# The front of a transformer layer in groups of 1, 1, 2, 2 and 2 tiles instead of four groups of two

**Profiler page.** One profiled execution on the slowest core, in us unless ns is written; L12 is line 12 of the kernel. 1 busy time (PEld: TensorE's weight loads), 2 busy tenths in 40 slices (PEclk: granted clock), 3 DMA queues, 4 the chain that ended last, 5 costly groups with the idle time before them and its releaser, 6 DMA issues. The chain is left out here.

```text
span 3748.8 us, 32350 instructions
## 1 busy us (share of the span) xinstructions
PE 2443.9 (65%) x10344; PEld 1176.9 (31%) x10344; DVE 2231.7 (60%) x5398; ACT 659.4 (18%) x1471; POOL 1959.2 (52%) x2064
## 2 busy tenths in 40 slices
PE   8869686668877676677676776777243543543665
PEld 5644345443434343223334443223010110110111
DVE  2330899775467676855568677756577666775000
ACT  2341232231212112201122213111010001000000
POOL 0000344444556566655556566656677767776553
PEclk9879887689998787788888787888566766756777
DMA  7325898879999999999999999999999999999895
GB/s 229 114 74 183 311 329 286 302 271 379 405 404 401 389 387 395 369 406 406 407 391 402 374 406 390 387 407 396 409 409 410 406 405 401 409 401 409 301 320 204
DMA packets 427455, 1320.00 MB, mean 352 GB/s; under 512 B 54280, under 2 KB 75920, under 8 KB 425112
## 3 DMA queue, kind: packets, MB, share of 16 engines
q0 software_dynamic: 294912, 1073.87, 73.8%
q1 hardware_dynamic: 132376, 244.06, 17.9%
HBM read 1290.69 MB, written 32.60 MB: 353 GB/s over the span
## 5 line engine op out<-in xcount | busy, mean ns | idle before, releaser
L1561 DVE CUSTOM_DVE_ANT_0 u_ring<-u_ring,ps 128x1024 f32<-128x1024 f32 x1024 | 1232.5, 1218 | 525.5 <-DMA u_ring<-peer_u,idx_u 512.3
L859 POOL DMA_INDIRECT u_ring<-peer_u,idx_u x1024 | 976.9, 954 | 1039.7 <-DVE dots L1561 439.9
L1993 PE MATMUL ps<-v_ring,spread 128*32 128x512 f32 x4096 | 756.8, 876 | 942.7 <-DMA v_ring<-peer_v,idx_v 942.4
L870 POOL DMA_INDIRECT v_ring<-peer_v,idx_v x1024 | 977.7, 955 | 710.8 <-PE ps L1993 442.5
L1993 PEld LDWEIGHTS ps<-v_ring,spread 128*32 128x32 f32 x4096 | 151.8, 139 | 1368.4 <-issue 1366.6
L1739 PE MATMUL ps<-front 128*128 128x512 f32 x1024 | 454.4, 601 | 2.2 <-ACT front L1107 2.2
L1739 PEld LDWEIGHTS ps<-front 128*128 128x128 f32 x1024 | 193.8, 193 | 265.9 <-issue 265.8
L1935 PE MATMUL ps<-front 128*128 128x512 f32 x512 | 232.5, 612 | 9.0 <-DVE front L1477 9.0
L1858 PE MATMUL ps<-front 128*128 128x256 f32 x768 | 197.3, 415 | 5.7 <-DVE a_max L1343 4.2
L1858 PEld LDWEIGHTS ps<-front 128*128 128x128 f32 x768 | 156.6, 210 | 60.7 <-issue 37.4
L1935 PEld LDWEIGHTS ps<-front 128*128 128x128 f32 x512 | 99.0, 197 | 146.1 <-issue 146.1
(11 more groups left out here) (232 smaller groups left out, 2638.1 us busy)
## 6 DMA issues: line engine op xcount, KB each, us to landing
front<-w_in SPq DMA_DIRECT2D x76, 1024.0 KB, 11.6
front<-w_out SPq DMA_DIRECT2D x32, 1024.0 KB, 12.0
front<-peer_w_query SPq DMA_DIRECT2D x32, 1024.0 KB, 11.7
u_ring<-peer_u,idx_u POOLq DMA_INDIRECT x1024, 9.2
v_ring<-peer_v,idx_v POOLq DMA_INDIRECT x1024, 9.2
front<-c_bias_all SPq DMA_DIRECT2D x32, 320.0 KB, 6.3
front<-x SPq DMA_DIRECT2D x16, 512.0 KB, 6.7
front<-cs_rows SPq DMA_DIRECT2D x8, 1024.0 KB, 8.1
```

Source lines behind the costliest of these rows:

```text
L859: nc.gpsimd.indirect_dma_start(k.u_ring[:, n % RU, :], None, io["peer_u"][0], bass.IndirectOffsetOnAxis(ap=k.idx_u[:, t % 2, j:j + 1], axi ...
L870: nc.gpsimd.indirect_dma_start(k.v_ring[:, n % RV, :], None, io["peer_v"][0], bass.IndirectOffsetOnAxis(ap=k.idx_v[:, t % 2, token:token + ...
L1561: nc.vector.tensor_tensor_reduce(out=row, in0=row, in1=k.un_ps, scale=1.0, scalar=0.0, op0=ALU.mult, op1=ALU.add, accum_out=k.dots[:, t % ...
L1993: last = mm(k.acc_ps[32 * j:32 * j + 32, half * 512:(half + 1) * 512], centres[:, at:at + 32], k.v_ring[:, n % RV, half * 512:(half + 1) * ...
```

**Timings so far.**

- time, median of 3 (lowest, highest): 3760.76 us (3758.26, 3761.77)
- time of the profiled execution: 3750.54 us
- its span: 3748.8 us
- mean granted TensorE clock: 0.788
- first gather of `peer_u`, last: 387.6 us, 3461.7 us
- TensorE busy in the first 370 us: 303.7 us
- busy: TensorE, VectorE, ScalarE, GpSimd: 2443.9, 2231.7, 659.4, 1959.2 us
- bytes moved by DMA: 1320.00 MB, 353 GB/s over the span

**Computes.**

```python
u = rmsnorm(h, mix_norm[i])
proj = u @ w_in[i]                      # 1024 -> 768 + 2576 + 1536 columns
qkv_a, in_b, qkv_c = jnp.split(proj, [A_QKV, A_QKV + B_IN], axis=-1)
y_a = mixer_a(qkv_a, ...)               # banded attention, 2 key tiles
y_b = mixer_b(in_b, ...)                # convolution, chunked scan with a state
y_c = mixer_c(qkv_c, ...)               # banded attention, 5 key tiles, relative bias
h = h + jnp.concatenate([y_a, y_b, y_c], axis=-1) @ w_out[i]
u = rmsnorm(h, ffn_norm[i])
# expert network, per token: 8 heads, 2 key halves, top 16 of 256 pairs
q = (u @ w_query).reshape(b, s, PEER_HEADS, 2, PEER_KEY_DIM // 2)
sc = jnp.einsum("bshtd,htkd->bshtk", q, sub_keys)
# best_i, gates: 8 * 16 = 128 experts for each token
ue = jnp.take(expert_u, it, axis=0)
ve = jnp.take(expert_v, it, axis=0)
act = jax.nn.gelu(jnp.einsum("td,ted->te", xt, ue), approximate=False) * gt
h = h + jnp.einsum("te,ted->td", act, ve)
gate = jax.nn.sigmoid(rmsnorm(h, ple_norm[i]) @ ple_w_gate[i])
h = h + gate * (p[i] @ ple_w_proj[i])
```

**Patch.** The groups hold 1, 1, 2, 2 and 2 tiles (`SIZES`), so the weight blocks, the bias of mixer C, the bias of mixer A and the sub keys are loaded five times instead of four. Buffers keep the size of two tiles and a one-tile group uses the first half. The two query units of group 0 that are left over lie in slots 0 to 9 instead of 2 to 19. Group 1 (tile 1) lies in slots 10 to 82, group 2 (tiles 2 and 3) in 82 to 210, and the last two in 210 to 460 and 460 to 708, where groups 2 and 3 lay in 204 to 456 and 456 to 708. Counts that semaphores are waited for follow the group sizes through `times`, `group_of`, `lt_of`, `last_of`, `c_first` and `score_count`. The rest of the diff replaces `GT`, `t % GT` and `t // GT` in this manner on every engine.

```diff
-GT = 2
-GROUPS = TILES // GT
+SIZES = (1, 1, 2, 2, 2)
+GROUPS = len(SIZES)
+FIRST = [sum(SIZES[:g]) for g in range(GROUPS)]
+GT = max(SIZES)
...
 def tiles_of(g):
-    return range(g * GT, g * GT + GT)
+    return range(FIRST[g], FIRST[g] + SIZES[g])
+
+
+def last_of(g):
+    return FIRST[g] + SIZES[g] - 1
+
+
+def group_of(t):
+    return next(g for g in range(GROUPS) if t <= last_of(g))
+
+
+def lt_of(t):
+    return t - FIRST[group_of(t)]
+
+
+def times(g, lt):
+
+    return sum(size > lt for size in SIZES[:g + 1])
 
 
 def c_items(g, half):
 
     return [(half * 4 + i, t) for i in range(4) for t in tiles_of(g)]
+
+
+def c_first(g, half):
+
+    return C_HEADS * FIRST[g] + half * 4 * SIZES[g]
...
-FRONT_SPANS = [(22, 204), (204, 456), (456, 708)]
+FRONT_SPANS = [(10, 82), (82, 210), (210, 460), (460, 708)]
...
     late = query_steps(0, [2, 3])
     for i, step in enumerate(late):
-        put(2 + 18 * i // len(late), step)
+        put(10 * i // len(late), step)
     for g, (begin, end) in zip(range(1, GROUPS), FRONT_SPANS):
...
             g, unit, half = at
-            for lt in range(GT):
+            for lt in range(SIZES[g]):
                 if half == 0 or unit == "akv":
                     plan.take(("p", g, unit, lt), pool, 1, copies_of.get(unit, 1), hold=True)
...
     def load_x(t):
-        sp.dma_start(k.x_in[:, t % 2, :], rows(x, t)).then_inc(k.x_here[t % 2], 16)
+        lt = lt_of(t)
+        sp.dma_start(k.x_in[:, lt, :], rows(x, t)).then_inc(k.x_here[lt], 16)
...
+    def stored(g):
+
+        for lt in range(GT):
+            if times(g - 1, lt):
+                act.wait_ge(k.h_out[lt], 16 * times(g - 1, lt))
+                act.wait_ge(k.un_out[lt], 16 * times(g - 1, lt))
...
-        act_fn(raw[:, B_CONV - 1:], ps[:, 0:NG], ACT.Copy).then_inc(copied_, 1)
-        act_fn(k.xbc[:, c, :], ps[:, 0:NG], ACT.Identity, scale=k.taps[:, c, B_CONV - 1:B_CONV],
+        act_fn(raw[:, B_CONV - 1:B_CONV - 1 + n], ps[:, 0:n], ACT.Copy).then_inc(copied_, 1)
+        act_fn(k.xbc[:, c, 0:n], ps[:, 0:n], ACT.Identity, scale=k.taps[:, c, B_CONV - 1:B_CONV],
                bias=k.conv_bias[:, c:c + 1]).then_inc(copied_, 1)
```

More of the change, by code:

```diff
@@ L382, in __init__ @@
         program = whole_program(0)
-        self.sq_no = {at: n for n, at in enumerate((g, unit, lt) for g in range(GROUPS) for unit in ("akv", "aq", "ck", "cq") for lt in range(GT))}
+        self.sq_no = {at: n for n, at in enumerate((g, unit, lt) for g in range(GROUPS) for unit in ("akv", "aq", "ck", "cq") for lt in range(SIZES[g]))}
         self.pv_no = ordinals(program, "a_v", "c_v")
@@ L639, in begin @@
     def begin():
-        load_x(0)
-        load_x(1)
+        for t in tiles_of(0):
+            load_x(t)
         load_block(0)
@@ L696, in before_out @@
     def before_out(g):
-        copied(("y_t", "b", g * GT + GT - 1, 1))
-        for lt in range(GT):
-            sp.dma_start(k.h[:, lt, :], rows(x, g * GT + lt)).then_inc(k.h_in[lt], 16)
+        copied(("y_t", "b", last_of(g), 1))
+        for lt, t in enumerate(tiles_of(g)):
+            sp.dma_start(k.h[:, lt, :], rows(x, t)).then_inc(k.h_in[lt], 16)
         sp.dma_start(k.gain_row, io["ffn_norm"][0].partition_broadcast(P)).then_inc(k.row_gain_in, 16)
@@ L705, in keep_tiles @@
     def keep_tiles(g):
-        for t in tiles_of(g):
+        for lt, t in enumerate(tiles_of(g)):
             sp.wait_ge(k.un_full, t + 1)
-            sp.dma_start(rows(k.un_all, t), k.un[:, t % GT, :]).then_inc(k.un_out[t % GT], 16)
-            sp.dma_start(rows(k.stream, t), k.h[:, t % GT, :]).then_inc(k.h_out[t % GT], 16)
+            sp.dma_start(rows(k.un_all, t), k.un[:, lt, :]).then_inc(k.un_out[lt], 16)
+            sp.dma_start(rows(k.stream, t), k.h[:, lt, :]).then_inc(k.h_out[lt], 16)
         if g + 1 < GROUPS:
-            for lt in range(GT):
+            for lt in range(SIZES[g]):
                 filled(("o", g, 1, lt))
@@ L793, in sync_program @@
             g, half, n = at
-            i = half * 4 + n // GT
-            if n % GT == GT - 1 and i + 2 < C_HEADS:
+            i = half * 4 + n // SIZES[g]
+            if n % SIZES[g] == SIZES[g] - 1 and i + 2 < C_HEADS:
                 copied(step)
@@ L799, in sync_program @@
             copied(step)
-            sp.dma_start(k.cs_rows[at[0] * GT * B_HEADS:(at[0] + 1) * GT * B_HEADS, :], k.csT[:]).then_inc(k.cs_out, 16)
+            first, n = FIRST[at[0]] * B_HEADS, SIZES[at[0]] * B_HEADS
+            sp.dma_start(k.cs_rows[first:first + n, :], k.csT[0:n, :]).then_inc(k.cs_out, 16)
         elif kind == "b_seg":
             seg_rows(*at)
-        elif kind == "y_t" and at[0] == "b" and at[1] % GT == GT - 1 and at[2]:
-            before_out(at[1] // GT)
+        elif kind == "y_t" and at[0] == "b" and at[1] == last_of(group_of(at[1])) and at[2]:
+            before_out(group_of(at[1]))
         elif kind == "n2":
@@ L898, in root @@
         return act_fn(mean, mean, ACT.Sqrt, bias=k.eps[:, 0:1], scale=1.0 / width)
+    def stored(g):
[3 more added lines that the diff above has]
+                act.wait_ge(k.un_out[lt], 16 * times(g - 1, lt))
     def n1(g):
         if g:
[L903 to L907, removed]
+            stored(g)
+        for lt in range(SIZES[g]):
+            act.wait_ge(k.x_here[lt], 16 * times(g, lt))
             ins = act_fn(k.xn[:, lt, :], k.x_in[:, lt, :], ACT.Square, accum_out=k.ms[:, lt:lt + 1])
             chain.link(ins)
-        root(k.ms[:, 0:2], D).then_inc(k.n1_root, 1)
+        root(k.ms[:, 0:SIZES[g]], D).then_inc(k.n1_root, 1)
         act.wait_ge(k.n1_rs, g + 1)
-        for lt in range(GT):
+        for lt in range(SIZES[g]):
             act_fn(k.xn[:, lt, :], k.x_in[:, lt, :], ACT.Copy, scale=k.ms[:, lt:lt + 1]).then_inc(k.xn_full, 1)
@@ L1026, in dt_soft @@
         act.wait_ge(k.dt_soft, g + 1)
-        chain.link(act_fn(k.soft[:, 1, :], k.soft[:, 1, :], ACT.Exp, scale=-1.0))
-        act_fn(k.soft[:, 1, :], k.soft[:, 1, :], ACT.Ln, bias=1.0).then_inc(k.dt_exp, 1)
+        part = k.soft[:, 1, 0:SIZES[g] * B_HEADS]
+        chain.link(act_fn(part, part, ACT.Exp, scale=-1.0))
+        act_fn(part, part, ACT.Ln, bias=1.0).then_inc(k.dt_exp, 1)
     def cs(g):
         b, ps, copied_ = filled(("cs", g))
-        n = GT * B_HEADS
+        n = SIZES[g] * B_HEADS
@@ L1033, in cs @@
         if g:
             act.wait_ge(k.cs_out, 16 * g)
[L1035 to L1038, removed]
+        act_fn(k.cs[:, 0:n], ps[:, 0:n], ACT.Copy).then_inc(copied_, 1)
+        act_fn(k.csT[0:n, :], ps[0:n, P:2 * P], ACT.Copy).then_inc(copied_, 1)
@@ L1048, in y_n @@
     def y_n(g):
         copied(("c_out", g, 1))
-        copied(("a_out", g * GT + GT - 1))
+        copied(("a_out", last_of(g)))
         if g:
-            act.wait_ge(k.yn_full, 2 * GT * g)
-        parts = [y[:, lt, :] for y in (k.y_a, k.y_c) for lt in range(GT)]
+            act.wait_ge(k.yn_full, 2 * FIRST[g])
+        parts = [y[:, lt, :] for y in (k.y_a, k.y_c) for lt in range(SIZES[g])]
         for i, part in enumerate(parts):
             chain.link(act_fn(k.junk, part, ACT.Square, accum_out=k.ms[:, 2 + i:3 + i]))
-        root(k.ms[:, 2:6], 512).then_inc(k.yn_root, 1)
+        root(k.ms[:, 2:2 + 2 * SIZES[g]], 512).then_inc(k.yn_root, 1)
@@ L1110, in q_t @@
         _, ps, copied_ = filled(("q_t", t, u))
[L1111 removed]
+        act_fn(k.qT[:, lt_of(t), :], ps, ACT.Copy).then_inc(copied_, 1)
     def q_s(t, u):
         _, ps, copied_ = filled(("q_s", t, u))
[L1115 removed]
+        o, lt = (times(group_of(t), lt_of(t)) - 1) * QUERY_UNITS + u, lt_of(t)
         if o:
[L1117 to L1118 removed]
+            act.wait_ge(k.sc_out[lt], o * 16)
+        act_fn(k.sc[:, lt, :], ps, ACT.Copy).then_inc(copied_, 1)
     def g_exp(kk):
@@ L1257, in vector_program @@
     by_tile = lambda ap: ap.rearrange("p (t h) -> p t h", h=B_HEADS)
-    row_of = lambda j: k.rows[:, j:j + 1, :].broadcast_to([P, GT, B_HEADS])
+    row_of = lambda j, size: k.rows[:, j:j + 1, :].broadcast_to([P, size, B_HEADS])
     def filled(key):
@@ L1315, in head_roots @@
         dve.wait_ge(k.rooted, k.root_no["root", g, kind] + 1)
-        at, n = dict(a=(0, 20), ck=(20, 16), cq=(36, 16))[kind]
-        chain.link(nc.vector.reciprocal(k.hm[:, at:at + n], k.hm[:, at:at + n]))
-        for lt in range(GT):
+        at, n = dict(a=(0, 10), ck=(20, 8), cq=(36, 8))[kind]
+        part = k.hm[:, at:at + n * SIZES[g]]
+        chain.link(nc.vector.reciprocal(part, part))
+        for lt in range(SIZES[g]):
             if kind == "a":
@@ L1398, in dt @@
             dve.wait_ge(k.rows_in, 48)
-        tt(by_tile(k.soft[:, 0, :]), by_tile(ps[:, 0:GT * B_HEADS]), row_of(0), ALU.add).then_inc(copied_, 1)
+        n = SIZES[g] * B_HEADS
+        tt(by_tile(k.soft[:, 0, 0:n]), by_tile(ps[:, 0:n]), row_of(0, SIZES[g]), ALU.add).then_inc(copied_, 1)
     def dt_soft(g):
         copied(("dt", g))
-        chain.link(ts(k.soft[:, 2, :], k.soft[:, 0, :], 0.0, None, ALU.max))
```

(19 more changed lines are left out.)

188 lines of the change are left out of this document (98 added, 90 removed).

**Estimate beforehand.** TensorE's front work for three tiles was to bound slots 10 to 210, starving the DMA engines: 245 + 20 + 744 puts slot 210 at 1009 us against about 988, the rest unchanged, a loss of about 20 us; 3778 us, range 3705 to 3835.

**Outcome.** Change in run time: +1.4%.

The changed kernel took 3813.35 us (median of 6 runs, 3810.12 to 3817.86) against 3760.15 us for the kernel before (median of 6, 3754.83 to 3769.5). The ratio is 1.014, with a 95% interval of 1.0127 to 1.0154: slower by about 53 us. The prediction had said slower, by 18 us, at 3778 us.

A forecast was written before the change was run, and what follows sets the result against it.

The forecast's parts named there:

- the sign: Whole kernel: slower, 3778 us; chances 0.50 slower, 0.13 within 0.2%, 0.37 faster.
- The first gather comes at about 245 us, 142 us earlier.: Opening: a one-tile first group halves most of 320 us of TensorE work; first gather at about 245 us instead of 387.6.
- The fifth pass costs 113 us of DMA, and the price lies on the path.: Weights' queue: some 41 MB more at 2.75 us per MB, 113 us of DMA on the path.
- a net gain of 30: Opening against fifth pass: 142 us saved less 113 us of DMA, about 30 us net in favour.
- The stage of slots 0 to 210 follows TensorE: 595 us of work at a density of 0.8, 744 us, and 20 us for slots 0 to 10.: Slots 10 to 210: three tiles' front 535 plus value sums 60 us of TensorE work, 744 us at density 0.8.
- the 330 us of front work for two tiles: Slots 10 to 210 before the change: two tiles' front put at about 330 us of TensorE, besides some 57 for value sums.
- the forecast shift of slot 210: Slot 210: expected at 1009 us (245 + 20 + 744) against about 988 before the change.
- fewer slots per tile would loosen the crowd on VectorE: Slots 10 to 210: tighter attention chains keep DMA share at 0.92, some 690 us, kernel about 3727 us; faster given 0.37.
- What follows slot 210 is unchanged.: From slot 210 to the end: nothing gained or lost against the kernel before.

**Why the prediction had the sign right and a third of the size.**

**The main cause.** In slot n one gather of `peer_u` rows is issued and a tile's dot products are formed; the front's steps lie between the slots. The change doesn't shorten the front of tile 1, it moves it behind the first gather, into a stage whose slots already waited for the front's steps and not for the DMA engines. Ahead of the first gather TensorE's busy time fell from 321 to 170 us and the start came 146.4 us earlier. In the stage from the first gather to slot 210 it rose from 460 to 600 us, at an almost unchanged density (TensorE's busy share of the stage) of 0.74 and 0.75, and the stage grew by 174.0 us, from 623.0 to 797.0. The gathers can't use the earlier start: GpSimd stood idle 415 us of the 797 because the slots' dot products hadn't freed a ring buffer, while those dot products waited 19 us for rows. Each engine runs one program in which slots and front steps alternate, so that the slots go at the front's pace: VectorE stood idle 197 us of the 797 for TensorE and ScalarE. With 122 of the stage's megabytes left out (seven eighths of almost every gather up to slot 210) the stage still took 774 us and the kernel 3790.35 us, 1.0092 of the kernel before. That rules out the DMA engines as what sets it. And with tile 1's front put back ahead of slot 0, still as a group of its own, the part from slot 10 to the last gather took 3046 us, as in the kernel before (3052) and not as in the changed one (3259); that kernel lost its 100 us in the opening.

**"The first gather comes at about 245 us, 142 us earlier."** Right: 241.2 us, 146.4 earlier. Most TensorE work there scales with the tiles: 30 us for the output projection of one tile against 57 for two.

**"The fifth pass costs 113 us of DMA, and the price lies on the path."** The bytes were right, 42 MB for the fifth pass over the weights; the price was wrong. They are moved where DMA engines have time left. With seven eighths of the fifth pass's bytes left out, 32 MB that the sum had priced at 88 us, the kernel took 1.0104 of the time before instead of 1.014: some 14 us, with intervals that overlap a little. I had set this price against the 142 us as a net gain of 30, and then found a loss by another sum, that of the stage. A cost per byte can hold only where the DMA share is at 1.0, from slot 210 on; no run tried it there.

**"The stage of slots 0 to 210 follows TensorE: 595 us of work at a density of 0.8, 744 us, and 20 us for slots 0 to 10."** This sum had the mechanism, and the mis-sized term is the density. TensorE was busy 600 us in the stage, as forecast, but at 0.753, so that it took 797.0 us where 764 were forecast, 33 us too few. The trace of before showed 0.74 over the same slots, with 0.79 only in its later part (700 to 970 us). The changed kernel, too, had 0.80 in slots 82 to 209; what pulled it down were slots 0 to 81, with tile 1's front, at 0.66 (0.68 before). That 595 came out is partly luck: the 330 us of front work for two tiles were read from a part of the stage (over all of it they are 420), the 535 for three tiles doesn't follow from them (one and a half times 330 is 495; 564 were measured), and the value sums took 37 us and not 60. Two deviations hid most of this. The kernel before reaches slot 210 at 1010.6 us and not at 988 as I had it, 23 us, and the first gather came 4 us earlier than forecast. So the forecast shift of slot 210, 21 us, stands near a measured one of 27.6.

**A group of one tile fills the engines no better.** One hope was that fewer slots per tile would loosen the crowd on VectorE. The crowd did loosen: in slots 10 to 81 VectorE was busy 0.69 of the time instead of 0.89. But TensorE's density there rose only from 0.64 to 0.68. Put ahead of the slots, beside almost no gathers, a one-tile group took 232.65 us, some 212 without its last two query units, while a second tile adds 146.4 us to a group of two. Ahead of the first gather, too, the density was 0.70 with one tile and 0.83 with two. It fits that the handovers between TensorE, ScalarE and VectorE inside a group hardly shrink with its size, though no run measured them one by one: in the stage TensorE waited 4.6 us for transfers and 186 of its 197 idle us for those two engines, the longest totals being 29.6 us in the scan and 27.9 us in mixer C's attention. With dot products of an eighth of their width up to slot 210, 192 us less for VectorE, the kernel was 24 us faster than the changed one.

**What TensorE's work itself is worth.** With half of the large matmuls of tiles 1 to 3 left out TensorE was busy 129 us less and the stage 54 us shorter, the kernel some 39 us faster; the matmuls had become longer (693 instead of 606 ns, at a mean granted clock of 0.73 instead of 0.83), and TensorE waited 40 us more for the other two engines and 36 us more for weights. The same cut for the two tiles that stood in this stage before the change left out 95 us of TensorE work and made the stage 26 us shorter; of that lead of slot 210, 28 us, slot 256 kept 12, behind slots at a DMA share of 1.01, and the kernel took 0.9987 of the time, with an interval that holds 1. So TensorE's throughput is a part of what sets the stage, more so with three tiles than with two, and not all of it.

**"What follows slot 210 is unchanged."** This is the step that failed, a term put at nothing without a reason: from slot 210 to the last gather 29.9 us were lost, and 1.0 behind it. By the profiled executions the forecast shift of 21 us became 58.5, which is 37.5 more: 33 by the density, 31 behind slot 210, less the 23 of the misread slot 210 and the 4 of the earlier gather. The last two groups moved from slots 204 and 456 to 210 and 460. From slot 256 to the last gather, with the same 1535 gathers, kernels with the old slots took 2300.6 to 2304.4 us and kernels with the new ones 2321.8 to 2325.6 us, whether they had four groups or five.

What those slots cost depends on what stands ahead of them. The kernel before with only this move was 9 us slower (ratio 1.0024, 1.0012 to 1.0036), because it gained some of it back ahead of slot 256. The changed kernel with the last groups back in their old slots was 12 us slower than with the new ones, not faster: slot 210 came 64.2 us later than before the change and the last gather 63.1 us later. There "unchanged behind slot 210" holds, and the whole loss lies in the stage ahead, 833.1 us long. So the new slots are a trade: they cost 22 to 25 us late and relieve the stage ahead, in the changed kernel by more than that, in the kernel before by less. The loss of 53 us can't be shared out between the slots and the front of three tiles, since the move of the slots costs 9 us in one kernel and saves 12 in the other; with the slots of before, the groups of 1, 1, 2, 2 and 2 alone make the kernel some 64 us slower (3822.07 us, ratio 1.0171).

**What stays open.** No single relief gave back the 53 us, and how much of the stage each handover between the engines costs wasn't tried. That the chain of handovers sets the stage is what is left after half of the stage's bytes, 192 us of VectorE's work or 129 of TensorE's were left out, each by itself with a gain of 23 to 54 us in a stage of 797, and it is what the waits show; it wasn't shown by making the handovers shorter. Nor is it known why the slots of the last two groups matter by 22 to 25 us behind slot 256. The traces show the same gathers at 396 instead of 399 GB/s, some 80 more matmuls there, and the loss only in slots 256 to 707, none of it from slot 708 on.

**To carry to other kernels.**

To start a stream earlier pays only if the stream is what the following stage waits for; look at who waits for whom there. Here the gather queue waited 415 us for ring buffers and its consumers 19 us for data, so the earlier start bought nothing by itself. Work that was moved out of the serial opening came back at the density of the stage that took it in, and that density is to be read from the trace over the whole stage (0.74 here), not hoped for; and a price in bytes isn't to be charged where the DMA share is not full (32 MB left out there gave some 14 us, not 88).

**What was not expected.**

To leave out 122 MB of 245 that the stage moves changed its length by 3%, from 797.0 to 774.3 us, with the DMA share at 0.51 instead of 0.85: a share of 0.85 to 0.90 looked close to a limit and was not one. And a shift of two groups by six and four slots, with no other change, cost the kernel before 22 us behind slot 256 and gave it some 9 to 14 us ahead of it.
